# A hybrid encoder layer on eight cores: projection groups in halves, a second set of query tiles, prompt rows spread by fours, and a new order of steps

**Profiler page.** How to read it: one execution, slowest core, us unless ns; L and a number is a source line. 1 busy time by engine, 2 the same in 40 slices (tenths; PEclk the granted TensorE clock), 3 DMA queues, 4 the chain that set the end, 5 groups by cost and what they waited for, 6 DMA issues and landing times.

```text
span 886.5 us, 9373 instructions; the slowest of 8 cores (870.9 to 886.5 us)
## 1 busy us (share of the span) xinstructions
PE 665.0 (75%) x2870; PEld 432.9 (49%) x2870; DVE 496.1 (56%) x1452; ACT 301.7 (34%) x699; POOL 265.8 (30%) x230
## 2 busy tenths in 40 slices
PE   4986999999899395984325776778776876776685
PEld 4976899877678393542003332424333332432232
DVE  4687664343878985625006746365564747456433
ACT  6666665233642222612003221332222132313223
POOL 3043410000023344323042443334333423442340
PEclk9996999999999796997556897889799989997879
DMA  7640634742779869968698899999999999999994
GB/s 201 183 138 24 205 119 142 240 162 84 255 245 277 288 186 329 301 210 253 222 279 296 302 332 323 321 332 328 332 336 336 335 333 333 334 304 340 322 335 158
DMA packets 48305, 229.87 MB, mean 259 GB/s; under 512 B 6368, under 2 KB 9696, under 8 KB 31616
## 3 DMA queue, kind: packets, MB, share of 16 engines
q0 software_dynamic: 27648, 167.78, 57.6%
q1 hardware_dynamic: 20608, 61.50, 21.6%
HBM read 228.61 MB, written 0.66 MB: 259 GB/s over the span
## 4 chain that ended last, share of the span: by engine, by line
PE 35%; DMA 25%; issue 16%; DVE 11%; ACT 5%; POOL 4%; another core or an unknown queue 2%; POOLq 0%; DVEq 0%; SPq 0%; ACTq 0%
DMA rows<-in_experts,idx 17%; PE acc L823 13%; PE tr L1261 10%; DMA urows<-in_experts,idx_p 6%; POOL rows L692 3%; DVE xcb L2107 3%; DVE junk L2397 3%; PE acc L828 1%; ACT a L1755 1%; PE acc L1239 1%; DMA stream<-in_w_query 1%; DVE urows L2363 1%; PE tr L986 1%; ACT diag L1761 1%
## 5 line engine op out<-in xcount | busy, mean ns | idle before, releaser
L1261 PE MATMUL tr<-rows,diag 128*128 128x512 f32 x512 | 270.8, 689 | 105.8 <-ACT diag L1761 105.6
L2397 DVE SCALAR_TENSOR_TENSOR junk<-rows,hf_s 128x1024 f32<-128x1024 f32 x128 | 155.4, 1226 | 159.2 <-DMA rows<-in_experts,idx 158.7
L1261 PEld LDWEIGHTS tr<-rows,diag 128*128 128x128 f32 x512 | 110.7, 222 | 254.6 <-issue 132.8
L692 POOL DMA_INDIRECT rows<-in_experts,idx x128 | 151.3, 1182 | 261.3 <-PE tr L1261 199.0
L823 PE MATMUL acc<-h_hi,w_hi 128*128 128x462 f32 (+1 forms) x272 | 103.5, 380 | 12.9 <-DVE h_lo L2041 11.1
L823 PE MATMUL acc<-h_lo,w_hi 128*128 128x462 f32 (+1 forms) x272 | 100.2, 368 | 0.0
L823 PE MATMUL acc<-h_hi,w_lo 128*128 128x462 f32 (+1 forms) x256 | 94.0, 367 | 0.0
L670 POOL DMA_INDIRECT urows<-in_experts,idx_p x32 | 38.7, 1209 | 168.4 <-DVE idx_p L2304 98.5
L823 PEld LDWEIGHTS acc<-h_hi,w_hi 128*128 128x128 f32 x272 | 51.8, 190 | 23.9 <-DVE h_lo L2041 11.1
L1733 ACT ACTIVATE qyS<-acc 128x128 f32<-128x128 f32 x16 | 4.4, 277 | 166.1 <-PE acc L1239 93.4
L2107 DVE SCALAR_TENSOR_TENSOR xcb<-xp,taps,xcb 128x420 f32<-128x420 f32 (+1 forms) x48 | 51.8, 1084 | 11.3 <-ACT xcb L1542 9.8
(11 more groups left out here) (325 smaller groups left out, 885.9 us busy)
## 6 DMA issues: line engine op xcount, KB each, us to landing
wraw<-in_w_in SPq DMA_DIRECT2D x40, 512.0 KB, 4.4
stream<-in_w_query SPq DMA_DIRECT2D x16, 512.0 KB, 5.4
wq<-in_w_query SPq DMA_DIRECT2D x16, 512.0 KB, 23.8
wo_p<-in_w_out SPq DMA_DIRECT2D x8, 512.0 KB, 8.9
wo<-in_w_out SPq DMA_DIRECT2D x8, 512.0 KB, 10.9
xraw<-in_xT SPq DMA_DIRECT2D x8, 462.0 KB, 6.7
bias<-in_bias_s SPq DMA_DIRECT2D x8, 288.0 KB
rows<-in_experts,idx POOLq DMA_INDIRECT x128
```

The lines of the kernel that those rows point to most:

```text
L692: pool.indirect_dma_start(out=rows[p % RING][:], out_offset=None, in_=experts, in_offset=bass.IndirectOffsetOnAxis(ap=idx[:, n, j:j + 1], ...
L1261: mm = pe.matmul(st_y[:, h * 512:(h + 1) * 512], diag[:, p % RING], rows[p % RING][:, D + h * 512:D + (h + 1) * 512], start=(p == 0), stop ...
L2397: own.add(dve.scalar_tensor_tensor(junk[:, p % 2], rows[p % RING][:, 0:D], 1.0, hf["s"][:], ALU.mult, ALU.mult, accum_out=dots[:, n, j:j + ...
```

**Old kernel.**

| | us |
|---|---|
| median of 3 runs | 891.4 |
| lowest, highest | 890.41, 899.62 |
| profiled execution | 888.3 |
| its span, slowest core (7) | 886.5 |
| spans of the eight cores | 870.9 to 886.5 |

**Reference program.**

```python
def trunk(x, ...):
    hm = rms_norm(x, norm_mix_w[i])
    x = x + parallel_mixer(hm, w_in[i], rpb[i], ...)   # w_in is (1024, 3080)
    hf = rms_norm(x, norm_ffn_w[i])
    x = x + peer_ffn(hf, w_query[i], sub_keys[i], expert_u[i], expert_v[i])
    return rms_norm(x, norm_final_w)

def parallel_mixer(h, ...):
    q, k, v, z, xbc, dt_raw = jnp.split(h @ w_in, splits, axis=-1)
    att = neighbourhood_attention(q, k, v, rpb)        # 8 heads, window 8 x 16
    ssd = ssd_bidirectional(xbc, z, dt_raw, ...)       # 8 heads, two directions
    return jnp.concatenate([att, ssd], axis=-1) @ w_out

def retrieve(xb):                                      # the PEER layer, per block of tokens
    qry = (xb @ w_query).reshape(t, 8, 2, 128)
    s = jnp.einsum('thzk,hznk->thzn', qry, sub_keys)
    ...                                                # the best 16 of 16384 experts per head
    act = gelu(jnp.einsum('td,thkd->thk', xb, expert_u[idx])) * gate
    return jnp.einsum('thk,thkd->td', act, expert_v[idx])
```

**Change tried.** It does the following.

- `project(g, part)`: a group is done in two steps of four blocks each; other steps can stand between them, and two groups can be half done at once. Groups of the own tokens have a step of their own, `project_own`. `WR` goes from 3 to 2.
- The streamed query tiles have two sets of four (`SRING` = 8). The first four are loaded when the first 25 groups are done, the next four after the output projection, the others when the product that read the set is done.
- `spread_prompt` has eight stages of four rows (`VSTAGE`), each with 8 matmuls; v rows 8 to 31 wait for a stage of four. There are 16 `prompt_add`s instead of 8. All eight stages stand ahead of the sample's first query on TensorE; before, the last two stood behind it.
- The first u gather waits for the query product `qp` 2, the first v gather for the state products instead of the last group. GpSimd's order: u 0 to 23, v 0 to 11, u 24 to 27, v 12 to 15, u 28 to 31, v 16 to 31, sample.
- The sample's bias tables have eight buffers instead of three and are loaded together, after a group of k and v. The keys are loaded once for both batches instead of twice. The sample's output weights, `xo_s`, `ffn_s` and the first two query weights are loaded after the last projection group.
- All step lists, `T_TABLE` and the addresses are new. The prompt's dots were on VectorE before and are there now; the diff doesn't touch `prompt_dot`.

The core of the diff:

```diff
-    WR, XC = 3, 2
+    WR, XC = 2, 2
...
-            def project(g):
+            def project(g, part):
+
                 u_, s_ = GROUPS[g]
...
-                    for k in range(KD):
-                        mm = products(g, k)
-                mm.then_inc(summed, 1)
+                for k in range(part * HALF_K, (part + 1) * HALF_K):
+                    mm = products(g, k)
+                if part == 1:
+                    mm.then_inc(summed, 1)
...
             def streamed(b):
                 if b < STREAM:
+                    sp.wait_ge(summed, NB)
+                elif b < SRING:
                     sp.wait_ge(t_done, t_last([("po", half) for half in range(2)]))
                 else:
-                    sp.wait_ge(*stream_free(b - STREAM))
...
             def sample_out(k):
-                sp.wait_ge(summed, group_of("k", 2, 1) + 1)
+                sp.wait_ge(summed, NG)
...
             def sample_query(b):
-                sp.wait_ge(*((summed, NG) if b < 4 else (x_added, 4)))
+                sp.wait_ge(*((summed, NG) if b < 2 else (scored, NU) if b < 8 else (x_added, 4)))
...
                 elif p == 0:
-                    pool.wait_ge(summed, group_of("x", 3, 2) + 1)
+                    pool.wait_ge(t_done, T_AT[("qp", 2)] + 1)
...
-                pool.wait_ge(summed, NG)
+                pool.wait_ge(t_done, t_last([("st", 2, i) for i in range(4)]))
...
                 if p >= VR:
-                    pool.wait_ge(t_done, T_AT[("ps", p // VR - 1, 1)] + 1)
+                    pool.wait_ge(t_done, T_AT[("ps", (p - VR) // VSTAGE, 1)] + 1)
...
-                n = s_ * VR // TOPK
+                n = s_ * VSTAGE // TOPK
...
+                for half in range(2):
+                    for j in range(VSTAGE):
+                        p = s_ * VSTAGE + j
+                        mm = pe.matmul(to[half][32 * j:32 * j + CH_P], diag_p[:, n, p % TOPK],
+                                       vrows[:, p % VR, half * 512:(half + 1) * 512], start=True, stop=True)
+                    t_close(mm)
```

More of the change, by code:

```diff
@@ L215 @@
[L215 to L219, removed]
@@ L225 @@
[L225 to L229, removed]
@@ L292, in encoder_layer @@
                             for name, n in (("tmp", 2 * SSD_W), ("junk2", SSD_W), ("ssq2", 1)))
-        bias, biasP = sb("bias", [P, BIAS, KEYS_S]), sb("biasP", [P, 2, KEYS_P])
+        bias, biasP = [sb(f"bias{i}", [P, KEYS_S]) for i in range(HEADS)], sb("biasP", [P, 2, KEYS_P])
         logits, probs, probsT = sb("logits", [P, 2, KEYS_S]), sb("probs", [P, 2, KEYS_S]), sb("probsT", [P, 2, WINDOW * P])
@@ L566, in _ @@
+            load_keys()
+            streamed(7)
+            streamed(4)
+            streamed(5)
+            streamed(11)
+            streamed(9)
+            streamed(8)
+            w_use(31)
+            streamed(10)
+            streamed(13)
+            streamed(12)
+            streamed(14)
+            streamed(15)
+            w_use(32)
             w_use(33)
             w_use(34)
-            load(btw[:], between, btw_in)
-            streamed(4)
-            streamed(5)
-            streamed(6)
@@ L762, in _ @@
             up_rows(22)
+            up_rows(23)
             down_rows(0)
@@ L1405, in _ @@
+            spread_prompt(0)
+            project(44, 0)
+            weigh(2)
+            score(4)
+            project(43, 1)
+            spread_prompt(1)
             score(5)
+            turn(3)
+            project(44, 1)
+            weigh(3)
+            project(45, 0)
             score(6)
+            project(45, 1)
+            project(46, 0)
             score(7)
-            turn(3)
-            weigh(2)
+            turn_v_rest(2)
             turn(4)
+            project(46, 1)
@@ L1425, in _ @@
-            turn_yn("s")
-            turn(8)
             weigh(7)
             project_out_early(0)
+            spread_prompt(4)
             turn(9)
+            project_out(1)
+            turn(8)
+            spread_prompt(5)
             weigh(8)
@@ L2516, in _ @@
+            w_low(17)
+            masked()
+            x_low(2, 3)
+            evict(16)
+            x_low(2, 4)
+            w_low(18)
+            bias_and_max(0)
+            mixing("p")
             x_low(2, 5)
-            w_low(18)
-            evict(16)
+            mixing("s")
+            add_diag("p")
+            invert(0)
+            gated_sum("p")
             x_low(2, 6)
             x_low(2, 7)
-            mixing("s")
+            add_diag("s")
+            y_variance("p")
@@ L2538, in _ @@
+            invert(1)
             w_low(25)
-            bias_and_max(1)
             w_low(26)
-            invert(1)
+            evict(25)
+            take(1)
+            evict(26)
             w_low(27)
-            evict(25)
-            evict(26)
+            evict(27)
+            softplus_in(2)
+            softplus_out(2)
+            evict(28)
             w_low(28)
-            evict(27)
-            take(0)
-            evict(28)
-            take(1)
-            w_low(29)
             convolve(2, "B", 0, (1, 2))
+            token_weights(2)
@@ L2656, in _ @@
-            prompt_add(0, 0)
-            prompt_dot(26)
-            prompt_add(0, 1)
+            evict(38)
+            prompt_dot(15)
+            convolve(2, "x", 3, (1, 2))
+            prompt_dot(16)
+            x_tokens_rest(2, 0)
+            convolve(2, "x", 3, (3, 4))
+            evict(40)
+            prompt_dot(17)
+            w_low(34)
+            prompt_dot(18)
+            w_low(35)
+            x_tokens_rest(3, 0)
+            x_tokens_rest(3, 1)
+            prompt_dot(19)
@@ new lines, in _ @@
+            bias_and_max(2)
+            prompt_dot(20)
+            prompt_weights(0)
+            prompt_dot(21)
+            bias_and_max(3)
+            prompt_dot(22)
+            invert(2)
+            prompt_dot(23)
+            add_off("s")
+            w_low(36)
+            gated_sum("s")
+            w_low(37)
+            evict(42)
+            invert(3)
+            second_half(1)
+            prompt_add(0, 0)
+            prompt_add(0, 1)
+            take(2)
+            bias_and_max(4)
@@ new lines, in _ @@
+            gates(1)
+            y_variance("s")
+            w_low(38)
+            prompt_add(1, 0)
+            bias_and_max(5)
+            invert(4)
+            y_norm("s")
+            prompt_dot(24)
+            evict(44)
+            prompt_dot(25)
+            w_low(39)
+            prompt_dot(26)
+            invert(5)
+            prompt_dot(27)
+            bias_and_max(6)
+            prompt_add(1, 1)
+            take(3)
+            bias_and_max(7)
+            prompt_dot(28)
+            prompt_dot(29)
@@ L2659, in _ @@
+            invert(6)
+            evict(46)
+            take(4)
+            prompt_dot(30)
+            bias_and_max(8)
+            prompt_dot(31)
+            prompt_add(2, 0)
+            prompt_add(2, 1)
+            take(5)
+            prompt_weights(1)
+            bias_and_max(9)
+            invert(7)
+            prompt_add(3, 0)
+            prompt_add(3, 1)
             invert(8)
-            take(5)
-            prompt_dot(27)
             take(6)
```

997 lines of the change are left out of this document (485 added, 512 removed), and 42 rows, old and new, of the table T_TABLE.

**Predicted.** Sample row gathers set the last stretch, and the prompt's late chain delays their start. Five stages summed to a first sample gather at 406; plus 434.5 gave 840.5 of span, forecast 845 us, range 822 to 884.

**Effect.** New time over old: 0.955, so faster.

The changed kernel takes 852.3 us (median of 4 runs, 848.2 to 855.2), the kernel before 890.9 in the same comparison; the ratio is 0.955 with an interval of 0.947 to 0.963. The forecast was 845 with a range of 822 to 884. The profiled execution takes 852.6 us, its slowest core, now core 2, has a span of 850.9; the spans of the eight cores run from 825.3 to 850.9.

What follows compares the result with a forecast made beforehand.

Steps and rivals of the forecast that it cites:

- Output projection at 178: Kernel start to the prompt's output projection: 178 us instead of 184.07, half of two TensorE waits gone; bounds 170 and 184.
- First u gather at 210: Output projection to the prompt's first u gather: 32 us instead of 70.3, so 210, 44 us earlier; bounds 27 and 42.
- the 10.46 us of the stream: Before the first u gather: the late landing of streamed query weights, 10.46 us, disappears if the first four tiles have landed.
- The halves between the prompt's steps: Before the first u gather: three half groups, 7.9 us, instead of seven groups, 36.5 us, saving 28.6.
- 24th dot at 296: First u gather to the 24th prompt dot: 86 us, bounds 76 and 92, so the dot at 296.
- Weights ordered at 336: 24th dot to the last projection group's eviction, when sample weights may load: 40 us, bounds 33 and 58, so 336.
- First sample gather at 406: Ordering of sample weights to first sample gather: 406, 46 us earlier than before; bounds 385 and 445.
- the 45 us of loading: Ahead of the sample's queries: 12 weight tiles beside v rows 16 to 31, 14.7 MB at 326 GB/s, take 45 us.
- Rival 1: Chained v row landings ahead of the sample's queries delay its first gather to 427 or up to 445: 866 to 884; chance 0.17.
- 434.5 us behind it: First sample gather to the end: unchanged at 434.5 us, bounds 4.6 us more and 4 us less.
- rival 2: Two weight slots stall TensorE; 4 us uncovered 16 times puts the gather at 470, time 909; chance with smaller forms 0.08.
- The rule against the change: DMA engines alternate between queues by packet, so four v rows take 12.9 instead of 6.4 us beside weight loads; gather at 419.

Runs made afterwards that it cites:

- e6: The changed kernel with one set of four query tiles instead of two, tiles 0 to 3 loaded after the output projection: 868.8 us, ratio 0.978.
- e3: The changed kernel with every first half of a projection group moved to just ahead of its second half, so groups are whole: 868.6 us, ratio 0.966.
- e11: The changed kernel with the last two spread stages and their four additions moved behind the sample's first scores: 844.2 us, ratio 0.934.
- e1: The changed kernel with the spread back in four stages of eight rows: 862.0 us, ratio 0.959.

**Why the prediction held, and where its terms missed.**

The direction and the range held, and of the mechanism its main part: the block of the prompt's gathers ahead of the sample's is gone. That the sample's own indices would come earlier as well did not hold. The forecast of 845 lies 7.3 us below the measured median. Its steps, beside the means of the cores and the slowest:

- *Output projection at 178*: 177.9, slowest core 179.05. Right in size. Both waits of the earlier trace rows are nearly gone (0.4 and 0.6 us on core 2), but TensorE now waits 2.8 us for VectorE and 3.4 for the last output weight of the prompt, whose landing takes 17.21 us on the chain. The means moved by 5.2 us, near the half of the two waits that I took; the new waits weren't in the sum, so that is luck.
- *First u gather at 210*: 211.2, slowest core 217.2. The sum was right, one term wrong: I let the 10.46 us of the stream in the earlier trace rows go. It is there with 13.51, since tiles 4 to 7 are ordered only after the output projection. The second set still saves a second such wait (e6: 10.7 us). The halves between the prompt's steps, priced at 28.6, are worth 6.9 at this point by e3; the rest comes from the order, which stands fewer groups there.
- *24th dot at 296*: 297.0. Right, as was the doubt about VectorE: it works 72.6 of 85 us there, as in the earlier trace rows. That the dots stand on VectorE changed nothing.
- *Weights ordered at 336*: 341.4, slowest core 348.8. The 40 us were 44. I had taken 9.3 us for a landing when the DMA is little used, though its share there is 0.82 in the earlier trace rows; the landing of v rows on core 2's chain in this stretch took 12.70.
- *First sample gather at 406*: 415.4, slowest core 424.7. This is the step that missed. I let the sample's queries end at 392, earlier than the 409.4 of the earlier trace rows; they begin at 404.6 on average, and before the change began at 400.4. So the whole gain at the gather was the block on GpSimd. The term at fault is the 45 us of loading. I counted 12 tiles beside the v rows, 14.7 MB at 326 GB/s. But six more query weights wait only for the attention scores (`b < 8` in the diff) and are ordered into the same stretch. From 348 to 412 us, when core 2 begins the last spread, 18.9 MB pass at 295 GB/s and a DMA share of 0.94. The order of the six, and the two queues (loads q1, gathered rows q0: packets, MB, share):

```profile
356.27 19.25 SPq L511 DMA_DIRECT2D wq<-in_w_query  x6
...
q1 hardware_dynamic: 2868, 10.46, 50.7%
q0 software_dynamic: 2304, 8.39, 43.1%
```

The v rows are the 8.4 MB that I counted, the loads 10.5 instead of 6.3, 3.1 of them the six weights. On the eight cores 18.5 to 21.9 MB pass between the ordering of the first output weight and the first query, in 57 to 67 us. I put the queries' lateness down to these bytes; no run leaves the six weights out, so this is argued and not shown. Rival 1's links are real: v row 24 was released after 25.80 us of waiting. But they ran beside the weights, and their price is the 9.2 us by which e11 moves the first gather, not 21 to 39.
- *434.5 us behind it*: 426.2 on the slowest core, 422.6 on average, below my lower bound of −4. I put eight query tiles behind the gather, 1.5 MB more than before. They land ahead of it, and so do the last v rows: 135.61 MB pass behind it on core 2, where 137.76 passed on core 7 before. The 17th sample gather is issued 47.6 us after the first instead of 54.1, and from there to the end it is 375.0 against 377.5. With the last spreads behind the scores (e11) the stretch is 425.0. In stages of eight (e1) it is 419.0; why, these runs don't show.

On the slowest core the misses are +18.7 at the gather and −8.3 behind it, 10.4 us of span; the median lies 1.4 us above that span instead of the 4.9 that I added. The two misses fit one cause: what passes ahead of the gather no longer passes behind it. That they cancel in part was not foreseen, and is luck. So was the base: on core 7, from which all rows of before were, the sample's indices were the latest of the eight cores (421.8, the mean 413.6), and after the change its first gather came at 406.9.

Two weight slots, rival 2, stalled nothing: ScalarE now waits 37.9 us for groups to free a slot, where the earlier trace rows had 30.2, but no wait of TensorE for a remainder appears among its waits. One group waits 5.0 us for an eviction, at 238 us. The longest of TensorE's waits on core 2 up to 420 us, 13.7 us, lies at the start and was 11.1 on core 7 before. The next are these:

```profile
PE tr L1232 <- DMA wo<-in_w_out: 8.1, 1, 8.1
PE tr L1223 <- DMA vrows<-in_experts,idx_p: 6.5, 3, 3.7
PE acc L1243 <- DMA wo<-in_w_out: 6.1, 1, 6.1
```

The sample's output weights, ordered some 60 us later than before, are now waited for.

From 360 to 380 us on core 2, at a DMA share of 0.99, the v rows moved 2.95 MB and the loads 3.14. The rule against the change was that of the Trainium skill, "DMA: Bandwidth & Descriptors", section "Queues, rings and completion order", by which queues with work share an engine by packets. The trace agrees: half went to each. The gather that the estimate by this rule put at 419 came at 415.4, nearer to that than to my 406.

**What to carry to other kernels.**

When one queue serves two chains in order, ask which chain reaches it last, and price the change by that wait alone: here the block was 34 us, and the other chain's lead of 40 or 68 us brought the gather forward by 32. A loaded stretch needs all its bytes summed: go through every load whose wait lets it in, as here six weights whose wait named the scores. A step moved ahead of a wait moves the bytes out of the stretch behind it, so both ends have to be summed together.

**What was not expected of the hardware.**

Which core is slowest changes from one execution of the same kernel to the next: core 2 with 850.9 us, again core 2 with 842.3, then core 6 with 847.4, while core 7 had 831.7, 822.6 and 841.7. The lead is there early. In the second execution core 5 begins its first u gather at 204.1 us and core 2 at 215.2, and they reach the first sample gather at 401.7 and 421.8. The cores do the same work; what sets them apart in the first 200 us, these runs don't show. In the two executions of the earlier trace rows and of the result the spans differ by 15.6 us before and 25.6 after, but in the first execution of the kernel before in the first batch they differ by 24.6: it isn't the change that brought this.
